# A recurrence stage with four score banks, the turn ahead of the levels and the state ahead of the norm

### What is the reference?

```python
def chunk_step(state, inp):
    qc, kc, vc, lfc = inp
    cum = jnp.cumsum(lfc, axis=2)
    o_inter = jnp.einsum("bhtd,bhdv->bhtv", qc * jnp.exp(cum), state)
    rel = jnp.where(causal, cum[:, :, :, None, :] - cum[:, :, None, :, :], MASK_VALUE)
    decay = jnp.where(causal, jnp.exp(rel), 0.0)
    scores = jnp.einsum("bhtd,bhsd,bhtsd->bhts", qc, kc, decay)
    o = o_inter + jnp.einsum("bhts,bhsv->bhtv", scores, vc)
    last = cum[:, :, -1:, :]
    state = (jnp.exp(last[:, :, 0, :])[..., None] * state
             + jnp.einsum("bhsd,bhsv->bhdv", kc * jnp.exp(last - cum), vc))
    return state, o
...
o = rms_norm(o, out_gain) * gate
```

### What was edited?

It gives psA a fourth bank. On VectorE it puts the advance of the state, and then the decayed k and q of the next tile, ahead of the norm and the gate of the tile one back. On TensorE it puts the turn of kD ahead of the levels 0 and 1, and the three first levels directly behind one another. The names and the waits within each function stay.

```diff
@@ recurrence: tiles
-        psA = [at.ps(f"psA{i}", (P, NH, P)) for i in range(3)]
+        psA = [at.ps(f"psA{i}", (P, NH, P)) for i in range(4)]
         psK = at.ps("psK", (P, NH, P))
         psU = at.ps("psU", (P, NH, P))
         psO = [at.ps(f"psO{i}", (P, NH, P)) for i in range(2)]
@@ recurrence: VectorE
                         take_level(t, 2)
                         take_level(t, 3)
                         take_level(t, 4)
+                    if has(t):
+                        advance(t)
+                    if has(t + 1):
+                        to_and_from_state(t + 1)
                     if has(t - 1):
                         normalise(t - 1)
                         gate(t - 1)
-                    if has(t + 1):
-                        to_and_from_state(t + 1)
-                    if has(t):
-                        advance(t)
@@ recurrence: TensorE
                 for t in range(NT + 1):
                     if has(t):
                         pe.wait_ge(qk_in[t % 3], (t // 3 + 1) * 16)
-                        levels(t, (0, 1))
                         turn(t)
-                        levels(t, (2,))
+                        levels(t, (0, 1, 2))
                         update(t)
                     if has(t - 1):
                         output(t - 1)
```

### What does the profiler show before the change?

The page is one execution under the profiler, slowest core; times in us unless marked ns, Lnnn a source line. Parts: engine busy times, 40 slices in busy tenths (PEclk is TensorE's granted clock), DMA queues, the critical chain, the costliest instruction groups (busy, mean ns, idle before and its releaser), DMA issues. The chain is left out here.

```text
span 2835.3 us, 40900 instructions
## 1 busy us (share of the span) xinstructions
PE 2525.4 (89%) x12996; PEld 2116.5 (75%) x12996; DVE 1963.7 (69%) x2756; ACT 1660.9 (59%) x2759; POOL 685.0 (24%) x639
## 2 busy tenths in 40 slices
PE   7999999996773787878879997999999999997998
PEld 5878778775773575757768875888888888886886
DVE  3354555446565888898933448999999999996443
ACT  4537456463121676767832224888888888885442
POOL 0132333235111455454600011000000000002332
PEclk9999999998997898999989987999999999998999
DMA  5556747555874110100054334455554666214442
GB/s 183 200 174 213 244 151 272 181 189 218 292 255 147 34 35 12 39 8 12 9 199 149 139 126 167 148 177 208 176 209 176 237 237 241 115 45 144 134 145 89
DMA packets 187691, 434.42 MB, mean 153 GB/s; under 512 B 14881, under 2 KB 59041, under 8 KB 185505
## 3 DMA queue, kind: packets, MB, share of 16 engines
q1 hardware_dynamic: 155552, 299.44, 30.9%
q0 software_dynamic: 32000, 133.26, 12.6%
HBM read 311.48 MB, written 121.18 MB: 153 GB/s over the span
## 5 line engine op out<-in xcount | busy, mean ns | idle before, releaser
L2171 DVE TENSOR_TENSOR moe_wl<-moe_w,keep_wh 128x1024 fp32r<-128x1024 f32 x564 | 656.3, 1220 | 46.6 <-ACT keep_wh L2097 46.2
L2097 ACT ACTIVATE keep_wh<-moe_w 128x1024 fp32r (+1 forms) x564 | 565.1, 1053 | 62.0 <-PE moe_psU L2253 36.5
L1090 POOL TENSOR_SCALAR att_pr<-att_pr,att_coef 128x512 f32<-128x512 f32 (+3 forms) x160 | 232.2, 1465 | 236.2 <-DVE att_coef L1280 148.7
L606 PE MATMUL in_psM<-in_whi,in_hhi 128*128 128x512 f32 x640 | 255.7, 399 | 25.7 <-ACT in_hhi L373 19.4
L606 PE MATMUL in_psM<-in_wlo,in_hhi 128*128 128x512 f32 x640 | 253.6, 396 | 0.0
L606 PE MATMUL in_psM<-in_whi,in_hlo 128*128 128x512 f32 x640 | 253.6, 396 | 0.0
L1142 ACT ACTIVATE att_pr<-att_psS,att_nm 128x512 f32<-128x512 f32 (+3 forms) x320 | 196.5, 621 | 91.2 <-DVE att_nm L1257 89.1
L485 DVE TENSOR_TENSOR in_wlo<-in_wraw,in_whi 128x2048 fp32r<-128x2048 f32 (+1 forms) x64 | 132.4, 2069 | 144.2 <-ACT in_whi L381 144.1
L1385 PE MATMUL att_psS<-att_khi,att_qs 128*128 128x512 f32 (+3 forms) x320 | 145.2, 454 | 73.2 <-ACT att_pr L1142 70.2
L1257 DVE TENSOR_REDUCE att_nm<-att_psS 128x2 f32<-128x1024 f32 (+3 forms) x160 | 169.9, 1063 | 37.3 <-PE att_psS L1388 21.3
L1408 PE MATMUL att_psO<-att_v,att_wT 128*128 128x128 f32 (+1 forms) x1088 | 155.7, 287 | 13.6 <-ACT att_wT L1151 13.5
(11 more groups left out here) (327 smaller groups left out, 6256.5 us busy)
## 6 DMA issues: line engine op xcount, KB each, us to landing
in_wraw<-w_in SPq DMA_DIRECT2D x48, 1024.0 KB, 6.6
moe_w<-w_gate SPq DMA_DIRECT2D x16, 2048.0 KB, 10.5
moe_w<-w_up SPq DMA_DIRECT2D x16, 2048.0 KB, 15.4
moe_w<-w_down SPq DMA_DIRECT2D x16, 2048.0 KB, 21.1
decayed<-in_o POOLq DMA_DIRECT2D x16, 1796.0 KB, 8.4
rec_qk<-decayed SPq DMA_DIRECT2D x16, 1796.0 KB, 8.0
y_rows<-moe_y POOLq DMA_DIRECT2D x47, 512.0 KB, 4.3
tok<-in_st POOLq DMA_DIRECT2D x80, 256.0 KB, 3.5
```

The source lines that it names most:

```text
L606: last = pe.matmul(out_, l, r, start=(k == 0 and i == 0), stop=(k == KD - 1 and i == 2))
L1090: pool.tensor_scalar(pr1[:, i % 3, cut], pr1[:, i % 3, cut], coef[:, i % 2, 1, j:j + 1], None, ALU.mult).then_inc(scaled, 1)
L2097: act.activation(wh[:, ring(t, n)], raw(n, slot), ACT.Copy).then_inc(wh_ok, 1)
L2171: dve.tensor_tensor(wl[:, ring(t, n)], raw(n, slot), wh[:, ring(t, n)].bitcast(F32), ALU.subtract).then_inc(wl_ok, 1)
```

### What were the times without the change?

| | before |
|---|---|
| median of 3 runs | 2833.0 us (2832.97 to 2848.32) |
| profiled execution, its own time | 2837.0 us |
| its span | 2835.3 us |
| PE busy over the span | 2525.4 us (89%) |
| DVE busy | 1963.7 us (69%) |
| ACT busy | 1660.9 us (59%) |
| POOL busy | 685.0 us (24%) |
| DMA | mean 153 GB/s over the span |

### Faster or slower?

Run time went up by 1.6%.

The kernel with the change takes 2885.3 us (median of 4 runs, 2876.2 to 2887.6) against 2835.0 us before (median of 4 runs, 2833.0 to 2848.3): a ratio of 1.0157, with a 95% interval of 1.0137 to 1.0178. It is slower by 50 us, outside the forecast range.

A forecast was written before the change was run, and what follows sets the result against it. A loop through ScalarE, VectorE and TensorE was taken to bound the recurrence. Loop 23.5 us, tile 1 2.3 and first turn 0.5 made 26 us; with 2 us for the clock, 2861 us was expected, range 2853 to 2878.

The forecast's parts named there:

- The loop: Recurrence: output, square, sum, levels 2 to 4, decayed k, turn and update close the 10.27 us period; neither engine is full.
- The size of the loop's part: Recurrence, each tile: 1.68 us more over 14 full periods, 23.5 us in sum.
- The two levels: Levels 0 and 1, hidden beside VectorE's tail before, now between turn and update: about 1.95 us added a tile.
- The 0.27 us saved ahead of the turn: Ahead of the decayed k: norm and gate (1.32 us) leave, state steps (about 1.05 us) enter; 0.27 us saved.
- The clock, the step that failed: TensorE, 68% busy with one long idle piece: 2 us added for a slower start or stretches at half speed.
- The other side: The sum's wait shrinks, both idle pieces vanish: 2.05 us off 15 tiles, 2802 us; faster by over 1% given 3%.
- The first tiles: Tile 1 waits 2.3 us for level 4, advance and decayed k, then runs two formerly hidden levels: 2.3 us more.
- The start: Start of the recurrence: the first turn waits for its decayed k, 0.5 us.

### Why was the prediction wrong?

The kernel became 50 us slower, 47.5 us of it in the recurrence. The main cause, 27.6 us, is TensorE's clock: it fell to its lower level in or just behind the one idle piece of 3.81 us that the change leaves in each tile. The other 19.9 us are a longer loop. Both come from TensorE's new order, the turn of the decayed k ahead of levels 0 and 1. With that order alone put back the kernel took 0.9990 of the time before (0.9979 to 1.0000).

- **The loop.** The prediction said that the period is closed by a loop: output, square, sum, three level copies, decayed k, turn, levels, update, output; and that the change puts two levels into it. That held. With the idle piece before the turn filled by idle matmuls, the recurrence took 185.9 us against 166.0: 19.9 us for the loop, in them 1.6 us of the clock in a tile that the fill didn't reach.
- **The size of the loop's part.** It was forecast as 1.68 us a tile, 23.5 us over 14 periods, and is 1.34 (11.61 less 10.27), 18.8 us. The account of the 19.9 us closes: 18.8, plus the 1.6 us of the clock, plus some 1.6 us for the last tile's own longer way from turn to output, less some 2.2 us that only the kernel before lost (in its last two tiles the update waited 1.02 us for a late advance of the state), makes 19.8. The two levels were taken at 1.95 us, near the 2.02 us of their row, in which the tail of the last matmul stands; where levels follow one another without a wait they cost 2.69 us for three from start to start, so 1.79 for two, and turn to output grew by only 1.58 us (2.46 to 4.04). The 0.27 us saved ahead of the turn came out near, at 0.24. That the range was missed is not owed to this term, which erred to the other side.
- **The clock, the step that failed.** The prediction saw the idle piece of 3.8 us (measured 3.81) and added 2 us for a slower start or a few stretches at half speed, because the clock had been 1.00 with TensorE busy 79% of the time and it expected 68% now. It cost 27.6 us, the largest term of all: 213.5 us of the changed kernel less 185.9 us with the piece filled. In every full tile the levels behind the turn ran for the most part at a granted clock near 0.50, the lower level of 1.2 GHz, and the period was 13.22 or 14.09 us instead of 11.61. The mechanism was named, its term was mis-sized by more than ten times. The share of busy time was the wrong guide. Pieces of 1.00 and 1.06 us before had left the clock at 1.00 from 760 to 880 us at a busy share of 79%. With TensorE's order alone put back TensorE was busy for 83% of 800 to 840 us, but stood 1.71 us in one piece, and the mean clock there was 0.97; behind the piece of 3.81 us it fell each time.
- **The page that bears on it.** The Trainium skill, TensorE: Matmul & The Clock Gate, section "HAM oscillation — how this bites in real kernels", describes a loop in which short bursts of matmuls alternate with waits, and the clock falls again in every pass. The trace agrees, though the wait here is for VectorE: all 13 periods that begin behind a piece of 3.81 us took 13.2 to 14.1 us, with a granted clock of 0.50 for most of the three levels.
- **Contention.** That the levels were slow because the next qk was landing beside them was tried and fell: in the filled kernel they took 2.84 us at a DMA share of 1.01, against 4.47 and 4.92 in the changed kernel.
- **The other side.** The prediction's way to a faster kernel was that the sum's wait would shrink. It grew, from 2.93 to 4.47 us and more, as levels 0 and 1 are copied and then VectorE has nothing until the output. With the sum moved between levels 3 and 4, and the rest of the change as it was, the kernel went from a ratio of 1.0157 to 1.0050; with TensorE's order put back as well, to 0.9924 (0.9900 to 0.9948). So what the change had wanted could be had, but with the sum moved and not with the turn put first. What the fourth bank has in it wasn't tried apart.
- **The first tiles.** The prediction gave tile 1 a term of its own, 2.3 us: a wait of 2.3 us ahead of its turn, and then two levels that were hidden. The wait came (2.27 us), but not the cost: it stands where levels 0 and 1 of that tile stood, and from the first matmul to the second turn the kernel took 10.02 us against 10.21 before. The two levels are paid in the period behind it, which is one of the 14 already counted.
- **The start.** The stage's first matmul comes 2.8 us later than before. The first turn waits 0.68 us from the start of its decayed k, forecast as 0.5. The other 2.1 us lie ahead of the stage: VectorE starts that decayed k at 719.17 us instead of 717.07, and the kernel with TensorE's order put back, whose first tile begins as before the change, has it at 719.04 too. Why the stage before ended later isn't settled.

### What carries over to other kernels?

When a call moves in an in-order queue, write down the loop that closes the period and ask which side of its wait each piece of work stands on: work that ran in the shadow of the wait is free, and the same work behind it is paid nearly in full in each tile (here 1.58 of 1.79 us). Then look at the longest single idle piece that TensorE is left with, not at its share of busy time. Two pieces of 1 us that became one of 3.8 us cost more by the clock (27.6 us) than by the longer loop (19.9 us). Work that the loop doesn't need at that point, kept in the gap, here the two levels, avoids the longer loop and most falls of the clock (2 of 13 periods were left).

### What did the runs show of the hardware?

- The length of the idle piece doesn't decide alone whether the clock falls. In the profiled executions: behind 3.81 us it fell in 13 of 13 periods; behind 2.58 us (the sum moved) in 3 of 13, with the same 2.58 us before those in which it held; behind 1.71 us (TensorE's order put back) in 2 of 13; behind 1.21 us and less in none. Behind the 2.27 us ahead of the second turn it fell in each of the three kernels that have that piece. What picks the tiles out wasn't tried.
- The price of one fall: 1.57 us (11.43 less 9.86) behind an idle piece of 1.71 us, and 1.6 or 2.5 us (13.22 and 14.09 less 11.61) behind one of 3.81 us. A short wait can so cost nearly as much again as itself.
- The clock's part seems to differ from run to run: the changed kernel's fastest run (2876.2 us) had a mean granted clock of 0.951, and the other three (2884.2 to 2887.6 us) one of 0.944 to 0.945. The 27.6 us are read from the slowest of the four.
- VectorE's multiplies of the decayed k and q took longer when GpSimd's gate product ran beside them: 1.50 us instead of 0.42 in two tiles of the kernel before, and 0.48 to 0.87 instead of 0.41 in six tiles of the kernel with TensorE's order put back and the sum moved. Each ended 0.28 or 0.29 us behind GpSimd's product. VectorE's sum of squares beside the same product kept its 0.69 us (at 784.24 us of the kernel before). That the one holds up the other is read from the times and wasn't tried.
